# Seven block products instead of eight in the down projection of a decoder layer, with three chunks of K

### What does this kernel compute?

```python
    hn = rmsnorm(h, norm_ffn[layer])
    h = h + (jax.nn.silu(hn @ w_gate[layer]) * (hn @ w_up[layer])) @ w_down[layer]
return rmsnorm(h, norm_final)
```

### What was edited?

K is cut into chunks of 6, 8 and 8 tiles, each halved into two blocks of 3, 4 and 4 tiles (`KH`). There are 12 visits to a pair of output tiles (four pairs in each chunk). The first pair of each chunk, and the very last pair, multiply all eight blocks (`PLAIN`). The other eight use seven products with four sums of weight blocks (GpSimd) and four sums of v blocks (`t1` to `t4`, VectorE, once for each chunk). Casts of the weights move from GpSimd to ScalarE. After each of the seven products VectorE adds a bank to `h_t`, and product m waits for the add of product m-2. The new chunk's blocks of v are loaded while the last pair of the old chunk runs, and are cast and split between its adds and in the plain pair that follows. For each chunk x11, x21, x12, x22 and three blocks for the sums are loaded.

```diff
-        NA, NB_PART = 14, 7
+        KH, V_ROW = (3, 4, 4), (0, 6, 14)
+        NDN = 4 * len(KH)
+        PLAIN = (("a", "x11", 0, 0), ("c", "x21", 0, 0), ("b", "x11", 1, 0), ("d", "x21", 1, 0),
+                 ("a", "x12", 0, 1), ("b", "x12", 1, 1), ("c", "x22", 0, 1), ("d", "x22", 1, 1))
+        PLAIN_ADD = ((2, 0, 0), (4, 1, 0), (7, 0, 1), (8, 1, 1))
+        SEVEN_ADD = ((0, 0), (0, 0), (0, 1), (1, 1), (1, 1), (0, 1), (1, 0))
+        V_LOADS = (("x11", 0, 0), ("x21", 1, 0), ("x12", 0, 1), ("t1", 0, 0), ("t3", 0, 1), ("x22", 1, 1), ("t4", 1, 0))
...
+        def is_plain(n):
+            return n % 4 == 0 or n == NDN - 1
...
+                for m, (name, o, side_) in enumerate(PRODUCTS):
+                    pe.wait_ge(dn["low"], low_at(n, name))
+                    if fp == 1:
+                        pe.wait_ge(v_low_done, V_LOW_BEFORE + 8 * c + V_OPERAND[o])
+                    if m > 1:
+                        pe.wait_ge(dn["added"], ADDED_BEFORE[n] + m - 1)
+                    for kk in range(kh):
+                        last = product(bank[SEVEN_BANKS[fp][side_]][:, :], name, o, kk, kh, m in (0, 1, 3), True)
+                    last.then_inc(dn["done"], 1)
...
+        def next_chunk_vec(dve, c, m):
+
+            if m == 3:
+                v_low(dve, c, "x11")
+            elif m == 4:
+                v_low(dve, c, "x21")
+            elif m == 5:
+                v_sum(dve, c, "t1")
+                v_low(dve, c, "x12")
+            elif m == 6:
+                v_sum(dve, c, "t3")
+                v_sum(dve, c, "t2")
+                v_low(dve, c, "x22")
...
+        def down_vec(dve):
+            for n in range(NDN - 1):
+                c, fp = n // 4, n % 4
+                if is_plain(n):
+                    for (done_, i, half), names in zip(PLAIN_ADD, (("t4", "t1"), ("t3",), ("t2",), ("t4",))):
+                        down_add(dve, n, i, half, PLAIN_BANKS[i][half], done_)
+                        for x_, o in enumerate(names):
+                            if len(names) == 2 and x_ == 0:
+                                v_sum(dve, c, o)
+                            else:
+                                v_low(dve, c, o)
+                    continue
...
+                for m, (i, half) in enumerate(SEVEN_ADD):
+                    down_add(dve, n, i, half, SEVEN_BANKS[fp][PRODUCTS[m][2]], m + 1, SAME_BEFORE.get(m, 0))
+                    if fp == 3:
+                        next_chunk_vec(dve, c + 1, m)
+                    if c == 2 and 1 <= m <= 4:
+                        final_sum_vec(dve, fp - 1, *FINAL_OUT[m - 1], m - 1)
...
+        def next_chunk_act(act, c, m):
+
+            n = 4 * c
+            if m == 1:
+                part_cast(act, n, "a")
+            elif m == 2:
+                part_cast(act, n, "c")
+            elif m == 3:
+                v_cast(act, c, "x11")
+            elif m == 4:
+                v_cast(act, c, "x21")
+            elif m == 5:
+                v_cast(act, c, "x12")
+                part_cast(act, n, "b")
+            elif m == 6:
+                v_cast(act, c, "x22")
+                part_cast(act, n, "d")
```

More of the change, by code:

```diff
@@ L2373, in up_act @@
                     up_step_act(act, NFF // 2 - 1, b, i, last=b == 1)
-                    if b == 1 and i >= 3:
-                        v_cast(act, i - 3)
+                    if b == 1:
+                        next_chunk_act(act, 0, i)
         def up_vec(dve):
@@ L2421, in build @@
[L2421 to L2434, removed]
@@ L2450, in load_v @@
[L2450 to L2456, removed]
-            else:
[L2458 to L2487, removed]
-                else:
[L2489 to L2494, removed]
@@ new lines, in build @@
+        SEVEN_BANKS = {1: (D0, D1), 2: (Y0, Y1), 3: (D0, D1)}
+        TAIL_BANKS = ((D0, D1), (Y0, Y1))
+        V_LOADS = (("x11", 0, 0), ("x21", 1, 0), ("x12", 0, 1), ("t1", 0, 0), ("t3", 0, 1), ("x22", 1, 1), ("t4", 1, 0))
+        V_OPERAND = {o: i + 1 for i, o in enumerate(("x11", "x21", "x12", "x22", "t1", "t3", "t2", "t4"))}
+        V_SUM = {o: i + 1 for i, o in enumerate(("t1", "t3", "t2", "t4"))}
+        def is_plain(n):
+            return n % 4 == 0 or n == NDN - 1
+        PLAIN_CAST = PLAIN_LOW = ("a", "c", "b", "d")
@@ new lines, in build, with cast_order, low_order @@
+        SEVEN_CAST, SEVEN_LOW = ("a", "c", "s1", "s2", "s3", "s4", "d"), ("a", "c", "s1", "s3", "s2", "s4", "d")
+        AFTER_CAST, AFTER_LOW = ("s1", "s2", "s3", "a", "s4", "c", "d"), ("s1", "s3", "a", "s2", "c", "s4", "d")
+        def cast_order(n):
+            return PLAIN_CAST if is_plain(n) else AFTER_CAST if is_plain(n - 1) else SEVEN_CAST
+        def low_order(n):
+            return PLAIN_LOW if is_plain(n) else AFTER_LOW if is_plain(n - 1) else SEVEN_LOW
+        PARTS_BEFORE = [sum(len(cast_order(m)) for m in range(n)) for n in range(NDN + 1)]
@@ new lines, in build @@
+        SUMS_BEFORE = [4 * sum(not is_plain(m) for m in range(n)) for n in range(NDN + 1)]
+        DONE_BEFORE = [sum(8 if is_plain(m) else 7 for m in range(n)) for n in range(NDN + 1)]
+        ADDED_BEFORE = [sum(4 if is_plain(m) else 7 for m in range(n)) for n in range(NDN + 1)]
+        dn = {x_: sem("dn_" + x_) for x_ in ("done", "added", "sum", "high", "low")}
+        v_summed, v_high_done, v_low_done = ba_split, ba_done, ba_turned
+        V_SUM_BEFORE, V_HIGH_BEFORE, V_LOW_BEFORE = 1, 2, NCH
@@ new lines, in build, with low_at, part_raw @@
+        dn_loaded, LOADED_BEFORE = (qp["first"], qp["second"]), 16 * NQ
+        v_loaded = {o: x_load[i] for i, (o, _, _) in enumerate(V_LOADS)}
+        V_BEFORE = 32
+        dn_raw = (raw_gate, raw_up)
+        dn_hi = {**p_hi, "b": p_hi["s4"]}
+        dn_lo = {**p_lo, "b": p_lo["s4"]}
+        PAIR_OF = {"a": 0, "c": 0, "b": 1, "d": 1}
+        def low_at(n, name):
+            return PARTS_BEFORE[n] + low_order(n).index(name) + 1
+        def part_raw(n, name):
+            kh = KH[n // 4]
+            k = kh if name in ("c", "d") else 0
+            return dn_raw[PAIR_OF[name]][:, k:k + kh, :]
@@ new lines, in part_sum, with wait_place, load_part @@
+        def part_sum(n, name):
+            return p_sum[name][:, 0:KH[n // 4], :]
+        def wait_place(eng, n, name):
+            place_ = "s4" if name == "b" else name
+            if n == 0:
+                eng.wait_ge(up["done"], LAST_UP + BEFORE[place_] + 1)
+            elif is_plain(n - 1):
+                eng.wait_ge(dn["done"], DONE_BEFORE[n - 1] + PLAIN_FREE.get(place_, 0))
+            else:
+                eng.wait_ge(dn["done"], DONE_BEFORE[n - 1] + BEFORE[place_] + 1)
+        def load_part(sp, n, i):
+            c, fp = n // 4, n % 4
+            if n == 0:
+                sp.wait_ge(up["sum"] if i == 0 else up["low"], (4 if i == 0 else 7) * NFF)
+            elif i == 0:
+                sp.wait_ge(dn["low"], low_at(n - 1, "c" if is_plain(n - 1) else "s4"))
+            else:
+                sp.wait_ge(dn["low"], low_at(n - 1, "d"))
+            kt, row = 2 * KH[c], V_ROW[c] * P
+            sp.dma_start(dn_raw[i][:, 0:kt, :], w_cols(w_down[0][row:row + kt * P, :], (2 * fp + i) * P, kt)).then_inc(dn_loaded[i], 16)
@@ new lines, in load_v, with down_sp @@
+        def load_v(sp, c, o, freed):
+            kh, (k_half, t_half) = KH[c], {name: at_ for name, *at_ in V_LOADS}[o]
+            if freed is not None:
+                sp.wait_ge(*freed)
+            row = (V_ROW[c] + kh * k_half) * P
+            sp.dma_start(t_sum[o][:, 0:kh, :],
+                         scr_v[row:row + kh * P, t_half * HALF:(t_half + 1) * HALF].rearrange("(k p) t -> p k t", p=P)
+                         ).then_inc(v_loaded[o], 16)
+        def down_sp(sp):
+            load_part(sp, 0, 0)
+            load_part(sp, 0, 1)
+            for c in range(3):
+                last = 4 * c - 1
+                for b in range(2):
+                    sp.wait_ge(up_stored[b], 16 * (V_ROW[c] + 2 * KH[c]))
+                for i, (o, _, _) in enumerate(V_LOADS):
+                    load_v(sp, c, o, (up["done"], LAST_UP + i + 1) if c == 0 else (dn["done"], DONE_BEFORE[last] + i + 1))
+                    if c and i == 0:
+                        load_part(sp, 4 * c, 0)
+                        load_part(sp, 4 * c, 1)
+                for n in range(4 * c + 1, 4 * c + 4):
+                    load_part(sp, n, 0)
+                    load_part(sp, n, 1)
+                    if n == 1:
+                        up_store(sp, NFF // 2 - 1, 1)
+            load_v(sp, 2, "x12", (dn["done"], DONE_BEFORE[NDN - 2] + BEFORE["s2"] + 1))
@@ new lines, in down_pool, with low, total @@
+        def down_pool(pool):
+            g = nc.gpsimd
+            def low(n, name):
+                pool.wait_ge(dn["high"], PARTS_BEFORE[n] + cast_order(n).index(name) + 1)
+                src = part_sum(n, name) if name[0] == "s" else part_raw(n, name)
+                kh = KH[n // 4]
```

(187 more changed lines are left out.)

90 lines of the change are left out of this document (33 added, 57 removed).

### Where does the old version spend its time?

The page is one execution under the profiler, slowest core; times in us unless marked ns, Lnnn a source line. Parts: engine busy times, 40 slices in busy tenths (PEclk is TensorE's granted clock), DMA queues, the critical chain, the costliest instruction groups (busy, mean ns, idle before and its releaser), DMA issues.

```text
span 2260.6 us, 30786 instructions
## 1 busy us (share of the span) xinstructions
PE 2193.2 (97%) x11040; PEld 1826.8 (81%) x11040; DVE 1112.7 (49%) x1559; ACT 925.5 (41%) x1633; POOL 696.0 (31%) x529
## 2 busy tenths in 40 slices
PE   6899999999999999999999999999999999999998
PEld 4688787887887888888888887888788888878887
DVE  7522322324247656656656543424866666650044
ACT  5544344443445555555555541123533333330013
POOL 6786566566532111111111124331000000043340
PEclk8999999999999999999999999999999999999999
DMA  5111312213242102211211344251222222261221
GB/s 133 49 47 47 104 48 72 88 47 85 58 109 68 56 22 71 65 37 46 65 47 46 131 142 129 66 140 28 66 83 80 80 82 83 84 230 49 65 85 75
DMA packets 251922, 175.66 MB, mean 78 GB/s; under 512 B 41448, under 2 KB 225960, under 8 KB 251840
## 3 DMA queue, kind: packets, MB, share of 16 engines
q1 hardware_dynamic: 221776, 136.46, 20.7%
q10 hardware_dynamic: 30064, 38.10, 5.3%
HBM read 143.36 MB, written 31.18 MB: 77 GB/s over the span
## 4 chain that ended last, share of the span: by engine, by line
PE 84%; DVE 4%; ACT 3%; issue 3%; DMA 2%; POOL 1%; ACTq 1%; DVEq 1%; POOLq 1%; SPq 0%
PE bank L213 19%; PE bank L2269 16%; PE bank L1064 15%; PE bank L2510 10%; PE bank L1273 6%; PE bank L1523 2%; PE bank L1506 2%; PE bank L689 1%; PE bank L2285 1%; PE bank L1513 1%; PE bank L700 1%; PE bank L1560 1%; DVE own_sum_t L486 1%; PE bank L1555 1%; PE bank L1556 1%
## 5 line engine op out<-in xcount | busy, mean ns | idle before, releaser
L213 PE MATMUL bank<-u_hi,w_hi 128*128 128x512 f32 x704 | 311.0, 442 | 4.2 <-ACT z_next L1745 3.0
L199 POOL CAST w_hi<-raw 128x1024 fp32r<-128x1024 f32 (+1 forms) x60 | 61.2, 1021 | 712.5 <-PE bank L213 484.1
L213 PE MATMUL bank<-u_hi,w_lo 128*128 128x512 f32 x704 | 276.6, 393 | 0.0
L213 PE MATMUL bank<-u_lo,w_hi 128*128 128x512 f32 x704 | 276.4, 393 | 0.0
L2491 POOL CAST dn_hi<-dn_raw 128x896 fp32r<-128x896 f32 (+1 forms) x24 | 27.4, 1142 | 566.0 <-DMA dn_raw<-in_w_down 460.5
L213 PEld LDWEIGHTS bank<-u_hi,w_lo 128*128 128x128 f32 x704 | 132.3, 188 | 28.9
L201 POOL TENSOR_TENSOR w_lo<-raw,w_hi 128x1024 fp32r<-128x1024 f32 (+1 forms) x60 | 151.3, 2521 | 8.6
L213 PEld LDWEIGHTS bank<-u_hi,w_hi 128*128 128x128 f32 x704 | 133.8, 190 | 20.4 <-ACT z_next L1745 3.4
L213 PEld LDWEIGHTS bank<-u_lo,w_hi 128*128 128x128 f32 x704 | 134.0, 190 | 15.0 <-issue 1.9
L941 POOL TENSOR_TENSOR q_lo_s<-q_sum_s,q_hi_s 128x512 fp32r<-128x512 f32 x92 | 123.6, 1348 | 63.4 <-ACT q_hi_s L996 57.7
L1813 DVE SCALAR_TENSOR_TENSOR conv_out<-conv_in,conv_c,conv_out 128x1024 f32<-128x1024 f32 (+1 forms) x96 | 100.3, 1045 | 15.0 <-issue 12.0
(11 more groups left out here) (433 smaller groups left out, 5892.1 us busy)
## 6 DMA issues: line engine op xcount, KB each, us to landing
raw<-in_w_in SPq DMA_DIRECT2D x36, 512.0 KB, 4.0
raw_first<-in_w_in SPq DMA_DIRECT2D x24, 512.0 KB, 3.9
raw_second<-in_w_in SPq DMA_DIRECT2D x24, 512.0 KB, 4.7
row<-scr_rows ACTq DMA_DIRECT2D x24, 512.0 KB, 4.7
raw_gate<-in_w_gate SPq DMA_DIRECT2D x22, 512.0 KB, 3.9
raw_up<-in_w_up SPq DMA_DIRECT2D x22, 512.0 KB, 3.9
scr_v<-gate_out SPq DMA_DIRECT2D x44, 256.0 KB, 2.1
tmp<-scr_gate ACTq DMA_DIRECT2D x16, 512.0 KB, 3.5
```

The lines of the kernel that those rows point to most:

```text
L199: nc.gpsimd.tensor_copy(hi[:, 0:kt, :], raw[slot][:, 0:kt, :])
L213: last = nc.tensor.matmul(bank[dst][:, :], wpart[slot][wp][:, k, :], rhs[ap][:, k, half * HALF:(half + 1) * HALF], start=k == 0 and (wp, a ...
```

### How long did it take before?

| what | value |
|---|---|
| time, median of 3 (lowest to highest) | 2265.65 us (2264.63 to 2267.06) |
| the profiled execution's own time | 2262.31 us |
| its span | 2260.6 us |
| PE busy | 2193.2 us, 97% |
| PE weight load busy | 1826.8 us, 81% |
| DVE / ACT / POOL busy | 1112.7 / 925.5 / 696.0 us (49 / 41 / 31%) |
| granted TensorE clock, mean | 0.992 |
| chain that ended last, PE's share | 84% (line 2510, the down projection: 10%) |

### Faster or slower?

New time over old: 1.0085, so slower.

The changed kernel takes 2283.69 us (median of 4 runs, 2278.45 to 2289.5) against 2265.44 us before (2264.63 to 2267.06). The ratio is 1.0085, with a 95% interval of 1.0061 to 1.0109. It also scatters more: 11 us between its own runs, 2.4 us between those of before. The profiled execution, 2278.45 us, is the fastest of its runs, so its trace shows the loss at its smallest.

The account below looks back on a forecast made before the run. The down projection was taken as bound by TensorE alone: 87 fewer matmuls give 19.5 us, some 16 us come back, mostly as stalls at chunk changes, leaving 3.5 us: 2261 us, range 2251 to 2268.

Parts of the forecast that it names:

- Fewer matmuls: Down projection: matmuls fall from 1056 to 969, 87 x 0.225 = 19.5 us gained if TensorE stays fed.
- TensorE fed within a chunk: Seven-product pair: TensorE takes 18.9 us, GpSimd's eleven operations 15 us, VectorE's adds 7 x 0.68 us, so TensorE stays fed.
- The duration of GpSimd's work: Weight sums and low parts: operations of 512 columns near 1.35 us each, scaled from 2460 ns for about 900.
- likeliest case: Whole kernel: 19.5 us gained, some 16 us back, 2261 us; chance of faster by over 0.2% 0.50.
- VectorE's chain: Chunk changes: low parts and sums about 31 us, adds 5.5 us, against TensorE's 34 us; stalls 9 and 4 to 5 us.
- The first change of chunk: Start of the down projection: 6 us of stall come, two earlier waits of 2.2 + 1.6 us go, 2 us net.
- The way to the other side: Chunk changes: late transfers and block d's cast after x22 stall TensorE, 23 us or more, 2270 us; chance of slower 0.14.

### Why was the prediction wrong?

**The main cause.** At each change of chunk VectorE makes low parts and sums of v, the product of gate and up; each of these operations reads two tensors in SBUF, the on-chip memory. At the same time GpSimd makes the sums and low parts of the next pair's weights. The two engines hold each other up: a GpSimd operation of 512 columns takes 1.3 us alone and up to 3.3 us beside one of VectorE's, and ends 1.1 to 1.2 us after it; VectorE's 2.3 us become up to 3.4. With VectorE's operations replaced by ones of 2.29 us that read a single SBUF tensor, and all else the same, the kernel took 2261.1 us instead of 2283.7: 22.6 us, more than the whole loss of 18.3 us. GpSimd's busy time from the start of the down projection to its last matmul fell from 151.6 to 122.3 us. From the start of its first weight sum at a change of chunk to the end of the low part of block a, which TensorE waits for, GpSimd took 12.6, 14.5 and 13.6 us at the three changes of the changed kernel and 7.0, 8.8 and 8.8 us in that run (the operations of the first change have 384 columns, the others 512).

That run freed both engines, and how the 22.6 us divides between them is not shown. An estimate: with GpSimd free and VectorE's low parts and sums lengthened from 77.5 to 104.4 us in all, the kernel took 22.1 us more. In the changed kernel they take 90.5 us, which on that line gives 2272 us. By this some 12 us come from GpSimd's late parts and some 11 us from VectorE's own held operations.

The Trainium skill, SBUF — State Buffer, section "Who interferes with whom", has the rule: a VectorE instruction with two SBUF inputs contends with a GpSimd instruction that reads SBUF, and contention is an exclusive lock. The trace agrees: GpSimd's operation ended 1.2 us after VectorE's, which is nearly its whole length alone, and the add that reads one SBUF tensor and one bank kept its 0.68 us.

**Fewer matmuls: right.** The sum took off 87 matmuls of 0.225 us, 19.5 us. From the first to the last matmul of the down projection (us, then busy time of each engine) the kernel before, the changed one and the one with the one-input operations of 2.29 us had:

```profile
sum 245.90, PE 244.25 PEld 202.31 DVE 74.64 ACT 33.75 POOL 77.89; mean PE 122.13 PEld 101.16 DVE 37.32 ACT 16.88 POOL 38.95
...
sum 264.80, PE 232.62 PEld 187.84 DVE 157.69 ACT 92.11 POOL 151.55; mean PE 38.77 PEld 31.31 DVE 26.28 ACT 15.35 POOL 25.26
...
sum 243.20, PE 229.65 PEld 185.74 DVE 149.11 ACT 92.42 POOL 122.34; mean PE 38.28 PEld 30.96 DVE 24.85 ACT 15.40 POOL 20.39
```

The changed kernel took 18.9 us more than the one before, in place of 19.5 less. Waits make up 30.6 us of that gap of 38.4 (32.2 us against 1.6), and busy time beyond what 87 fewer matmuls leave the other 7.9 (232.6 us against 244.2 - 19.5 = 224.7). The span grew by 2.8 us less than 18.9, since the down projection began earlier.

**TensorE fed within a chunk: right.** In the first and second chunk TensorE did 45 or 46 matmuls in each 10 us between the changes, and GpSimd, with VectorE at its short adds, kept ahead. In the last chunk, whose adds stand among the final norm's sums, it waited 1.5 us for an add; the forecast had 1 us for that.

**The duration of GpSimd's work: the step that failed.** The prediction priced it at 1.35 us for 512 columns, from a mean of 2.46 us for about 900 columns over a stretch in which VectorE mostly did short adds. That is right where the engines do not meet (1.29 us), but at the changes of chunk VectorE works through some 31 us of two-input operations, and the forecast had no term for what that does to GpSimd. There single operations took up to 3.3 us, and those of two sums out of four had means of 2.0 and 2.1 us. Of TensorE's waits 24.9 us were for GpSimd's parts (some 2.5 us of them behind ScalarE's late cast of weight block d), to which the forecast had given nothing in its likeliest case. The sign was in the trace of the kernel before: the mean of 2.46 us hid low parts of 2.1 us and of 4.0 us for the same 896 columns.

**VectorE's chain: a real limit, but the second one.** The prediction let the third product of the second pair wait for an add behind eight low parts and four sums, about 31 us, and gave the three changes of chunk stalls of 6, 9 and 4 to 5 us, in the main for it. (With its own terms, 31 + 5.5 us and 3 to 5 us for late transfers against 34 us of TensorE's work, the last comes out at 5.5 to 7.5 us.) The length was right: the twelve operations took some 32 us at each of the two later changes. It was right because its price of 2.44 to 2.93 us already came from rows in which GpSimd held VectorE up; alone they take 2.29. The stalls measured 8.6, 12.5 and 9.6 us, but in the changed kernel only 7.3 us of all waits are for adds, and taking 3 us out of that chain at each change (one low part moved behind two adds) brought 2 us of 2283.7, within the scatter. With GpSimd free and VectorE's operations replaced by ones of 3.0 us the kernel took 2283.2 us, with 3.5 us 2301.2. So the chain is right behind: both must be short. The run without contention, at 2261.1 us, happens to hit the forecast's 2261 us, but that is in part luck: the forecast had some 20 us of stalls and nothing for a slower clock, and this run had 13.2 us of waits, 7.5 of them for adds, and 4.9 us of extra busy time.

**The first change of chunk: half right.** The wait of 2.2 us in the last step of the up projection went, as forecast, and the down projection began 2.8 us earlier. Of the 8.6 us of stall that followed, where 6 us were forecast, 7.2 us were for GpSimd's low part of block a and 0.3 us for VectorE's add.

**The clock: left out.** After the longer waits TensorE came back at a lower granted clock: 0.82 to 0.92 in the slices from 2010 to 2030 and at 2090, 2170 and 2190 us. Behind the wait of 7.2 us that ended at 2019.98 the matmuls began 0.43 us apart until 2022.7 and 0.23 us apart after it, the lower and then the upper of TensorE's two clock levels, 1.2 and 2.4 GHz. Between 2020 and 2030 it was 9.69 us busy with 35 matmuls, where 0.225 us each make 7.9: about 1.8 us in one slice, and most of the 7.9 us of extra busy time lies in such slices. Without the contention the waits were at most 3.3 us, the extra busy time was 4.9 us (229.6 against 224.7), and the mean clock 0.991 instead of 0.989.

**The way to the other side: the wrong one.** The forecast's strongest way to a slower kernel was late transfers and ScalarE's cast of weight block d behind its cast of v's block x22. With the cast of d moved ahead of that of x22, and the cast of block b ahead of that of x12, TensorE's waits for d went, those for block a grew, and the kernel took 2281.8 us, within the scatter of 2283.7. With the contention weakened first (one-input operations of 1.3 us), the same move brought 4 us, from 2264.3 to 2260.3. One thing stays untested: at each change of chunk GpSimd stands idle for 4 to 5 us ahead of the first sum of the next pair's weights, which are loaded only when block d's low part is done and take some 4 us to land. It does so in the changed kernel and in the run at 2261.1 us alike, so it is no part of the difference between them.

### What carries over to other kernels?

Before a gain on TensorE is paid for with work on VectorE and GpSimd, look whether both run at the same time, and whether VectorE's operations read two SBUF tensors: then add the durations of the two engines instead of overlapping them, or look for a way to give one of the two jobs to ScalarE or to operands in PSUM (neither was tried here; only the adds, with one operand in a PSUM bank, show that they keep their 0.68 us). A duration taken from a stretch in which the other engine is idle holds only there; a group's mean far above its minimum is the sign, so look at single instructions of each shape before a mean is scaled. Where two chains are nearly as long as each other, an experiment has to change one and keep the other's length, or it tells little.

### What did the runs show that I had not expected?

A `tensor_scalar` of 2048 float32 columns from SBUF to SBUF took about 1.3 us, and the same operation with a running total 2.29 us, as long as a two-input one. The Trainium skill, VectorE: DVE Perf Modes, section "The perf-mode tier table", lists 1227 ns and 2293 ns for one source and two in float32; the trace agrees. The fast form still met GpSimd: beside it some of GpSimd's operations of 512 columns took 2.1 to 2.3 us, where beside the form with a total they took 1.3. A reduction, a drain and a memset cost 0.53 us more than their two busy times.
